# Convolved FFNs: upward projections by 512-column passes, the two PSUM halves copied and summed ahead of the taps

### Which function is being tuned?

```python
def causal_dwconv(h, w, b):
    c = h.shape[-1]
    y = lax.conv_general_dilated(h, w[:, None, :].astype(h.dtype), (1,), [(CONV_WIDTH - 1, 0)],
                                 dimension_numbers=('NWC', 'WIO', 'NWC'), feature_group_count=c)
    return y + b

def conv_ffn(h, w_up, conv_w, conv_b, w_down):
    u = causal_dwconv(h @ w_up, conv_w, conv_b)      # CONV_WIDTH = 3
    gate, up = jnp.split(u, 2, axis=-1)
    return (jax.nn.silu(gate) * up) @ w_down
```

### Which lines change?

The convolved FFNs use `mm_wide` for the upward units too. Each unit now takes two PSUM banks. ACT copies the x-lo halves (512 columns) from PSUM to a new SBUF buffer `cs`, DVE adds the x-hi halves to it there, and both the bias-and-scale passes of ACT and the four tap passes of DVE read `cs` instead of PSUM. ACT's rounding of j-1 moves ahead of its tap passes, and DVE's lo part of j-1 ahead of its own. The projection before a convolved FFN rounds its bank count up to an even number.

```diff
@@ def ffn_pe
-                    if wide:
-                        last = mm_wide(pe, banks[half], *w, c.x_both[:, :, k, :], c.xhi[:, k, :], k, KD)
-                    else:
-                        last = mm3(pe, banks[0][:, half * T:(half + 1) * T], *w,
-                                   c.xhi[:, k, :], c.xlo[:, k, :], k == 0, k == KD - 1)
+                    last = mm_wide(pe, banks[half], *w, c.x_both[:, :, k, :], c.xhi[:, k, :], k, KD)
@@ def ffn_act, hidden(j, turn)
-        if conv is None:
-            b = (g0 + 2 * j) % 4
-            act.activation(c.cv[:, j % 2, :, :], c.ps_gemm[:, b:b + 2, T:2 * T], ACT.Copy).then_inc(c.rest_ready, 1)
-        else:
+        b, halves = (g0 + 2 * j) % 4, c.cv if conv is None else c.cs
+        act.activation(halves[:, j % 2, :, :], c.ps_gemm[:, b:b + 2, T:2 * T], ACT.Copy).then_inc(c.rest_ready, 1)
+        if j:
+            rounded(j - 1, turn, step)
+        if conv is not None:
+            act.wait_ge(c.bank_free, g0 + 2 * j + 2 + step * 2)
             for side in range(2):
-                act.activation(c.cv[:, j % 2, side, :], c.ps_gemm[:, (g0 + j) % 4, side * T:(side + 1) * T], ACT.Identity,
+                act.activation(c.cv[:, j % 2, side, :], c.cs[:, j % 2, side, :], ACT.Identity,
                                bias=tap(c, conv, j, side, 3, turn),
                                scale=tap(c, conv, j, side, 2, turn)).then_inc(c.tap_ready, 1)
-        if j:
-            rounded(j - 1, turn, step)
@@ def ffn_dve
-    def convolved(j, turn):
-
-        step = 0 if turn is None else turn * 4
+    def convolved(j, turn, step):
+
         m = NF * cnt.conv + j
-        split_lo(c, u0 + j + 2, None if turn is None else (turn, 4))
-        if j:
-            gate(j - 1, step)
-        bank = c.ps_gemm[:, (g0 + j) % 4, :]
         dve.wait_ge(c.tap_ready, 2 * m + 2 + step * 2)
         for back in (1, 2):
             for side in range(2):
                 v = c.cv[:, j % 2, side, back:T]
                 if back == 2:
                     dve.wait_ge(c.back_done, 2 * m + side + 1 + step * 2)
-                ins = dve.scalar_tensor_tensor(v, bank[:, side * T:(side + 1) * T - back],
+                ins = dve.scalar_tensor_tensor(v, c.cs[:, j % 2, side, 0:T - back],
                                                tap(c, conv, j, side, 2 - back, turn), v, ALU.mult, ALU.add)
-                ins.then_inc(c.back_done if back == 1 else c.conv_ready if side == 0 else c.bank_free, 1)
-        if j:
-            rest(j - 1, turn)
-        dve.wait_ge(c.bank_free, g0 + j + 1 + step)
+                ins.then_inc(c.back_done if back == 1 else c.conv_ready if side == 0 else c.conv_done, 1)
+        dve.wait_ge(c.conv_done, m + 1 + step)
@@ summed(j, turn), which now runs in every FFN
         b = (g0 + 2 * j) % 4
-        v = c.cv[:, j % 2, :, :]
-        dve.wait_ge(c.rest_ready, NF * cnt.wide + j + 1 + step)
+        v = (c.cv if conv is None else c.cs)[:, j % 2, :, :]
+        dve.wait_ge(c.rest_ready, NF * cnt.ffn + j + 1 + step)
         dve.tensor_tensor(v, c.ps_gemm[:, b:b + 2, 0:T], v, ALU.add).then_inc(c.bank_free, 2)
         if j:
             rest(j - 1, turn)
+        if conv is not None:
+            convolved(j, turn, step)
+            return
```

More of the change, by code:

```diff
@@ L407, in ahead_lo_dve, with ffn_pe @@
     c.dve.tensor_tensor(c.xlo2[:, s], c.xn2[:, s], c.xhi2[:, s].bitcast(F32), ALU.subtract).then_inc(c.xlo_ready, 1)
-def ffn_pe(c, cnt, name, wide):
+def ffn_pe(c, cnt, name):
     pe, u0, g0 = c.pe, FIRST_UNIT[name], cnt.out
     late = name in LATE_SCALED
-    per = 2 if wide else 1
+    per = 2
     def up(j, turn):
@@ L537, in ffn_act @@
     cnt.late += late
-    u0, g0 = u0 + NF, g0 + (NF if conv is not None else 2 * NF)
+    u0, g0 = u0 + NF, g0 + 2 * NF
     for n in range(KD):
@@ L622, in summed @@
             dve.wait_ge(c.scaled_ready, NF * cnt.late + j + 1 + step)
-    hidden = summed if conv is None else convolved
     for j in range(4):
-        hidden(j, None)
+        summed(j, None)
     with dve.Fori(0, NF // 4 - 1) as lap:
         for j in range(4, 8):
-            hidden(j, lap)
+            summed(j, lap)
     for j in range(NF // 4 * 4, NF):
-        hidden(j, None)
+        summed(j, None)
     split_lo(c, u0 + NF + 2, None)
@@ L636, in ffn_dve @@
     cnt.late += late
-    cnt.wide += conv is None
-    u0, g0 = u0 + NF, g0 + (NF if conv is not None else 2 * NF)
+    u0, g0 = u0 + NF, g0 + 2 * NF
     for n in range(KD):
@@ L1125, in normed_keys_dve, with project_pe @@
     c.dve.tensor_tensor(v, v, c.hinv[:, 0:2 * T], ALU.mult).then_inc(c.hn_used, 1)
-def project_pe(c, cnt, u0, ks, y_ready):
+def project_pe(c, cnt, u0, ks, y_ready, post=False):
     c.pe.wait_ge(*y_ready)
@@ L1134, in project_pe @@
         feature_tiles_pe(c, cnt, u0 + i, per, ks, c.y_hi, c.y_lo)
+    if post:
+        cnt.out += cnt.out % 2
 def project_act(c, cnt, u0, ks, src, ahead=False):
@@ L1160, in project_act @@
         split_below(split_hi, c, cnt, u + 3)
+    else:
+        cnt.out += cnt.out % 2
 def project_dve(c, cnt, u0, ks, post=None, ahead=None):
@@ L1179, in project_dve @@
                                           c.gains[:, post + k:post + k + 1], None, ALU.mult)
-            ins.then_inc(c.bank_free, 1)
+            banks = 1 if n + wide < KD else 1 + (cnt.out + 1) % 2
+            ins.then_inc(c.bank_free, banks)
             for k in range(n, min(n + wide, KD - 1)):
                 add_squares(c, cnt, k, k == 0, 0)
-            cnt.out += 1
+            cnt.out += banks
             continue
@@ L2051, in mix_e_pe @@
     attention_pe(c, cnt, jobs[1:], after)
-    project_pe(c, cnt, u0 + 11, 8, (c.e_y_lo, 2))
+    project_pe(c, cnt, u0 + 11, 8, (c.e_y_lo, 2), post=True)
 def zero_keys(c, name, buffers):
@@ L2324, in mix_o_pe @@
     attention_pe(c, cnt, jobs)
-    project_pe(c, cnt, u0 + 12, 4, (c.values_taken, cnt.job))
+    project_pe(c, cnt, u0 + 12, 4, (c.values_taken, cnt.job), post=True)
 def mix_o_act(c, cnt, o):
@@ L2454, in __init__ @@
     def __init__(self):
-        self.split = self.out = self.norm = self.sq = self.xn = self.ffn = self.late = self.wide = self.conv = self.post = 0
+        self.split = self.out = self.norm = self.sq = self.xn = self.ffn = self.late = self.conv = self.post = 0
         self.group = self.gained = self.unscaled = 0
@@ L2562, in build @@
         c.gate, c.hid = (c.work[:, i * 2 * T:(i + 1) * 2 * T].rearrange("p (a b) -> p a b", b=T) for i in range(2))
-        c.cv = c.work[:, 4 * T:8 * T].rearrange("p (s a b) -> p s a b", s=2, b=T)
+        c.cv, c.cs = (c.work[:, i * T:(i + 4) * T].rearrange("p (s a b) -> p s a b", s=2, b=T) for i in (4, 8))
         c.ss, c.pt = c.work[:, 0:3 * 1024].rearrange("p (a b) -> p a b", b=1024), c.work[:, 3 * 1024:4 * 1024]
@@ L2613, in build @@
         c.conv_ready = sem("conv_ready")
+        c.conv_done = sem("conv_done")
         c.scaled_ready = sem("scaled_ready")
@@ L2749, in _ @@
                 else:
-                    ffn_pe(c, cnt, name, not name.startswith("conv"))
+                    ffn_pe(c, cnt, name)
                 if name in AFTER:
```

### What did one profiled run look like?

One profiled execution on the slowest core, in us unless ns is written; L12 is line 12 of the kernel. 1 busy time (PEld: TensorE's weight loads), 2 busy tenths in 40 slices (PEclk: granted clock), 3 DMA queues, 4 the chain that ended last, 5 costly groups with the idle time before them and its releaser, 6 DMA issues.

```text
span 1770.3 us, 29141 instructions
## 1 busy us (share of the span) xinstructions
PE 1680.7 (95%) x10774; PEld 1504.5 (85%) x10774; DVE 1225.9 (69%) x2011; ACT 946.7 (53%) x1634; POOL 14.2 (1%) x20
## 2 busy tenths in 40 slices
PE   6999999899999999998899999889999999889997
PEld 5888897698888888887888889768999888689986
DVE  6666656667777777676677776757787666477775
ACT  5555453555555555556565554355665443356653
POOL 1000000000000000000000001000000000000000
PEclk9999999999999999999999999999999999999999
DMA  7454563245546554551355456305554653145542
GB/s 280 167 190 146 191 220 117 90 168 198 186 147 216 190 190 148 193 175 54 106 208 188 158 178 237 96 12 191 180 177 147 212 191 106 42 145 187 175 157 96
DMA packets 47793, 285.60 MB, mean 161 GB/s; under 512 B 6045, under 2 KB 6941, under 8 KB 24529
## 3 DMA queue, kind: packets, MB, share of 16 engines
q1 hardware_dynamic: 45072, 278.94, 45.0%
q10 hardware_dynamic: 2240, 4.67, 0.7%
q0 software_dynamic: 384, 0.68, 0.1%
HBM read 283.22 MB, written 1.05 MB: 161 GB/s over the span
## 4 chain that ended last, share of the span: by engine, by line
PE 87%; DVE 7%; ACT 4%; issue 2%; DMA 1%; ACTq 0%; DVEq 0%
PE ps_gemm L150 33%; PE ps_gemm L158 15%; PE ps_gemm L161 15%; PE ps_gemm L160 8%; PE ps_gemm L159 8%; DVE s_wlo L90 2%; PE ps_gemm L893 1%; PE ps_s L893 1%; ACT s_whi L81 1%; PE ps_gemm L918 1%; PE ps_sum L200 1%; PE ps_gemm L890 0%; PE ps_sum L842 0%; ACT s_work L941 0%; PE ps_gemm L1281 0%
## 5 line engine op out<-in xcount | busy, mean ns | idle before, releaser
L90 DVE TENSOR_TENSOR s_wlo<-s_wraw,s_whi 128x1024 fp32r<-128x1024 f32 (+3 forms) x604 | 625.2, 1076 | 402.1 <-ACT s_whi L81 402.0
L81 ACT ACTIVATE s_whi<-s_wraw 128x1024 fp32r<-128x1024 f32 (+3 forms) x602 | 534.1, 935 | 413.1 <-PE ps_gemm L161 206.8
L150 PE MATMUL ps_gemm<-s_xr,s_whi 128*128 128x256 f32 x2192 | 401.3, 286 | 8.0 <-DVE s_xr L379 4.4
L150 PEld LDWEIGHTS ps_gemm<-s_xr,s_whi 128*128 128x128 f32 x2192 | 343.7, 193 | 13.8 <-issue 9.6
L150 PE MATMUL ps_gemm<-s_xr,s_wlo 128*128 128x256 f32 x1096 | 310.8, 284 | 0.0
L158 PE MATMUL ps_gemm<-s_xr,s_whi 128*128 128x512 f32 x704 | 278.6, 397 | 4.9 <-DVE s_mem_v L796 3.1
L161 PE MATMUL ps_gemm<-s_xr,s_whi 128*128 128x512 f32 x704 | 278.2, 396 | 0.0
L150 PEld LDWEIGHTS ps_gemm<-s_xr,s_wlo 128*128 128x128 f32 x1096 | 211.0, 193 | 0.0
L161 PE MATMUL ps_gemm<-hid_r,s_whi 128*128 128x512 f32 x528 | 208.3, 394 | 0.0
L158 PE MATMUL ps_gemm<-hid_r,s_whi 128*128 128x512 f32 x528 | 207.8, 393 | 0.0
L160 PE MATMUL ps_gemm<-s_xr,s_wlo 128*128 128x256 f32 x704 | 196.9, 280 | 0.0
(11 more groups left out here) (371 smaller groups left out, 2186.9 us busy)
## 6 DMA issues: line engine op xcount, KB each, us to landing
s_wraw<-in_stream_dram SPq DMA_DIRECT2D x178, 1024.0 KB, 4.8
s_wraw<-in_stream_dram SPq DMA_DIRECT2D x96, 704.0 KB, 4.0
s_wraw<-in_stream_dram SPq DMA_DIRECT2D x16, 768.0 KB, 4.3
s_wraw<-in_stream_dram SPq DMA_DIRECT2D x14, 512.0 KB, 3.3
s_room<-in_o_bias_dram ACTq DMA_DIRECT2D x1, 1536.0 KB, 8.4
s_room<-in_mem_dram SPq DMA_DIRECT2D x4, 256.0 KB, 4.6
s_x<-in_x_dram SPq DMA_DIRECT2D x1, 1024.0 KB, 6.2
s_room<-in_e_alibi_dram ACTq DMA_DIRECT2D x1, 1024.0 KB, 6.0
```

The costliest lines, as they stand in the source:

```text
L81: c.act.activation(c.whi[:, slot, s], c.wraw[:, raw, s], ACT.Copy).then_inc(c.hi_ready, 1)
L90: last = c.dve.tensor_tensor(c.wlo[:, slot, s], c.wraw[:, raw, s], c.whi[:, slot, s].bitcast(F32), ALU.subtract)
L150: last = pe.matmul(out, a, b, start=start and i == 0, stop=stop and i == 2, skip_group_check=skip)
```

### What were the times without the change?

| | before |
|---|---|
| measured time | 1774.23 us median of 3 (1772.87 to 1776.59) |
| profiled execution, its own time | 1772.08 us |
| its span | 1770.3 us |
| PE, DVE, ACT busy | 95%, 69%, 53% of the span |
| mean granted TensorE clock | 0.990 |
| chain of waits by engine | PE 87%, DVE 7%, ACT 4% |
| tap operations (L520 on ACT, L600 on DVE) | x88 of 549 ns and x176 of 472 ns (medians), first at 1232.8 us, last at 1700.9 us |
| sum of the two halves in the plain FFNs (L616, DVE) | x88 of 682 ns (median) |
| silu of 256 columns from SBUF (L499, ACT) | 0.40 us |
| copy of 512 columns from PSUM in the plain FFNs (L517, ACT) | 0.58 us |
| a plain FFN, end of DVE's gating to start of ACT's rounding | 925.74 to 925.88 us |
| there, end of ACT's rounding to start of DVE's lo part | 931.85 to 932.03 us |

### Faster or slower?

The edit cost 2.0% of the run time.

The changed kernel takes 1810.06 us, the median of 4 runs (1806.86 to 1812.97), against 1774.44 us (1772.87 to 1776.59, 4 runs) before: a ratio of 1.0198, with a 95% interval of 1.0181 to 1.0216. The forecast was 1794 us with a range of 1781 to 1806 us, so the direction was right and the size, 36 us against 20, was not.

What follows compares the result with a forecast made beforehand. PE was taken to bound the kernel before, DVE in a chain with ACT after: 0.5 us more per unit, 23 us over 44 units, less about 1.5 us per FFN, gives +20 us: 1794 us, range 1781 to 1806.

Steps and rivals of the forecast that it cites:

- the sum of DVE's new round: Convolved FFN: split 2.28, gating 0.33, sum 0.68, handovers about 0.15 each, scale passes 1.00, taps 1.64, last wait 0.05: 6.3 us.
- the allowance: About 1.5 us taken off the added time in each convolved FFN, while DVE's idle time is used up.
- PE set the pace before: Convolved FFN before the change: units every 5.76 us, paced by PE, with DVE idle 1.17 us of each period.
- the wide passes take 0.19 us off each unit: PE's 512-column passes in the convolved FFNs: period 5.57 us instead of 5.76, at most 8.4 us over 2 x 22 units.
- DVE take over the pace: Convolved FFNs after the change: DVE's round exceeds PE's 5.76 us by 0.5 us, 23 us over 44 units.
- two handovers: DVE's sum to ACT's scale passes, and those back to DVE's taps: about 0.15 us each.
- DVE's slack: DVE's idle 1.17 us per period before the change; using it up takes about 1.5 us off each FFN's added time.
- The rival named for the other side: SBUF input shortens scale passes and taps by 0.3 us each: round 5.7 us; shorter handovers too, 1767 us; chance of faster 0.09.
- The silu of 0.40 us: Silu pass at 0.40 us against 0.55 us, taken to suggest that passes run shorter from SBUF than from PSUM.

### Why the forecast had the right side and too small a size

What holds: the main cause of the 36 us is a round trip between two engines that the change puts in series. DVE sums the two halves of a unit, ACT's two bias-and-scale passes wait for that sum, and DVE's taps wait for those passes. With the scale passes put ahead of the sum, reading the x-hi half from PSUM, and all other work as changed, the kernel took 1773.64 us against 1774.16 us before and 1810.06 us changed; DVE's idle 0.87 us ahead of the taps was gone and the round fell from 6.50 to 5.57 us. In that run the scale passes were also 0.09 us shorter, at most 4 us in all; the rest is the order.

The step that failed is the sum of DVE's new round, with the allowance taken off it. The forecast had 6.3 us in each of 44 rounds, less 1.5 us in each FFN, for 20 us. DVE gates once a unit, and a round is the time from one gating to the next. From the first to the last gating of the two FFNs, 42 rounds, the forecast makes 18.8 us (21.8 - 3.0); the traces show 33.0 us. Point by point:

- The forecast had PE set the pace before, and the wide passes take 0.19 us off each unit, at most 8.4 us. With the scale passes ahead, the rounds ahead of the loop last 5.57 us with DVE waiting for PE's progress, which bears that out. In the changed kernel none of it arrives: with three narrow passes per block and the new evacuation the kernel took 1807.57 us, within the spread of the changed one.
- It had DVE take over the pace, with a round of 6.3 us made of split, gating, sum, two handovers, scale passes and taps. The path was right, link for link; the sum over 2 x 16 columns shortened the round by 0.34 us. The size was not. Inside the loops the round measured 2.28 (split) + 0.34 (gating) + 0.68 (sum) + 0.18 (handover) + 1.10 (scale passes) + 0.14 (handover) + 1.67 (taps) + 0.12 (last wait) = 6.51 us, against 6.28 us by the forecast's terms. The scale passes were put at 1.00 us, the taps at 1.64 us, the last wait at 0.05 us and the handovers at 0.15 us each. The 0.22 us too little make 6.6 us over the 30 such rounds. Outside the loops the two handovers and the last wait were 0.03 to 0.04 us each and the round 6.16 us, so it is the loops, left out of the forecast, that lift the round above it.
- It took off 1.5 us in each FFN while DVE's slack is used up. No such time is seen: the first rounds are 6.17, 6.16 and 6.36 us, where they were 5.76, 5.76 and 5.63 us, and 6.16 us is the full round trip of units outside the loops. That is 3.0 us.
- It left out the returns of DVE's loop over four units. A return, 0.42 us, was hidden in DVE's idle 1.17 us of each round, and stands on the path once that idle time is gone. Six returns are 2.5 us. With DVE's loop written out the kernel took 1801.75 us, 8.3 us less than changed, since 0.2 us in each looped round went as well: its rounds were an even 6.30 us.
- It left out the ends of the upward parts. There the weight units for the downward part are smaller, and the last three rounds were 4.89, 5.82 and 3.87 us before; after they are 5.92, 5.49 and 5.50 us, since sum, passes and taps don't shrink with the units. That is 2.3 us in each FFN where 3 x 0.5 us was reckoned, 1.5 us too little in all.
- The rival named for the other side, that scale passes and taps run shorter from SBUF than from PSUM, is refuted. A scale pass took 596 ns from SBUF and 549 ns from PSUM (medians of 88; 558 ns with the passes put back on PSUM in the changed kernel), a tap 478 ns and 472 ns (medians of 176). The Trainium skill says in "VectorE: DVE Perf Modes", section "The TRN2 errata", that operations with an SBUF source pay a fixed extra latency on both engines; the trace agrees for ACT, with 47 ns, where the cycle table of that page gives 52 cycles of 1.2 GHz, an estimate of 43 ns. For DVE the same table has the SBUF source cheaper, by 62 cycles, and the trace does not agree: it was 6 ns dearer. The silu of 0.40 us that I set against 0.55 us differs in more than its source.

Together: 6.6 us for the looped rounds, 3.0 us for the slack, 2.5 us for the returns and 1.5 us for the ends are 13.6 us of the 14.2 us missing between the gatings. The remaining 5.2 us between the two profiled spans (38.2 us; 35.6 us between the medians) lie outside the upward parts and were not in the forecast. 3.0 us stand between the two FFNs, about half of it where PE's longer wait for the last hidden feature, 3.0 us instead of 0.5 us, was followed by a granted clock of 0.57 for 4 us, and half in another stage where the clock was low as well. 0.2 us stand behind the second convolved FFN, and 1.9 us ahead of the first, whose place scatters by 7 us between the traces. Why the clock fell in these stretches in one trace and not in another stays open.

### What carries over to other kernels?

Before a step is put between two that run on different engines, write down one full round of both engines with each handover in it, and compare it to the pace of the engine that is the bottleneck; it is the length of that round trip, not the busy time of the engines (DVE was busy for 82% of the time between the first and the last gating), that decides. If one of the consumers can read its input before the new step, as the scale passes could read the raw half here, the order alone was worth 32 to 36 us. Take the handovers from rounds in the same kind of code: inside the loops here each cost 0.14 to 0.18 us, outside 0.03 to 0.04 us. An idle time that is used up also uncovers what it hid, above all loop returns and the last unit of a stage: look for rounds that differ from their neighbours.

### What did the runs show of the hardware that was not expected?

- A pass of ACT over 256 float32 columns with bias and scale from SBUF columns is 47 ns longer with its input in SBUF (596 ns) than in PSUM (549 ns, medians of 88).
- A return of DVE's loop cost 0.42 us, and every round in the loop 0.2 us: rounds of 6.50, 6.50, 6.53 and 6.93 us became 6.30 us when the loop was written out. The same handover from DVE's sum to ACT's passes took 0.18 us in ACT's loop and 0.04 us outside it, and outside both loops the round was 6.16 us. In the loops the values of waits and the addresses come from registers; whether that is the reason, and how the time divides between the two, was not tried.
- After PE had waited 3.0 us for the last hidden feature, the granted clock fell to 0.50 for some 3 us in the first convolved FFN and stayed at 1.00 in the second, in one execution. With DVE's loop written out it fell behind both waits, the second time to 0.50 for 5 us.
- Joining two matmuls of 256 columns into one of 512 saves PE little: a unit took 5.76 us as 48 matmuls of 256 columns and 5.57 us as 16 of 512 and 16 of 256, 3% less, which any 0.2 us of new wait outweighs.
